# One block for the input projection and the block compression of a two-layer hybrid decode step

## The edit

Both phases become one block. The `cmp` branch is turned ahead of the gate matmuls, whose result goes to another PSUM bank. The gates' bias and sigmoid and the small copies move into the compression's loop. `w1` for K is loaded and copied in two parts, ahead of the table `pe_cmp` and of `w1` for V, and GpSimd makes the copy of V. Twelve pages of the second half are loaded by SyncE's queue during the units; eight more are issued by ScalarE at the seam, and SyncE issues the last twelve behind the gates. The low part is written over the raw weights, so that a raw buffer comes free only with its unit's matmuls (`proj_done` in place of `low_done`). Buffers of the compression lie elsewhere, so that chunks 0 to 2 wait for no gate matmul and chunk 3 does.

```diff
-        high, low = sb("pw_high", [P, SLOTS, KT, P], F32R), sb("pw_low", [P, SLOTS, KT, P], F32R)
+        high = sb("pw_high", [P, SLOTS, KT, P], F32R)
+        low_parts = nc.alloc_sbuf_tensor_at("pw_low", [P, RAWS, KT, P], F32R, offset=cst["raw_at"])
...
                 if u >= RAWS:
-                    sp.wait_ge(low_done, u - RAWS + 1)
+                    sp.wait_ge(proj_done, u - RAWS + 1)
...
-                for m in range(LATE + 2 * (u - SPREAD0), min(LATE + 2 * (u - SPREAD0) + 2, 32)):
-                    if u >= SPREAD0:
-                        first_page(sp, m)
-            sp.wait_ge(low_done, NU - RAWS + 1)
+                for n in range(2 * (u - SPREAD0), 2 * (u - SPREAD0) + 2):
+                    if 0 <= n < ROW_UNIT - LATE:
+                        first_page(sp, LATE + n)
+                    elif 0 <= n < ROW_UNIT - LATE + ROW_UNIT - ROW_SHARE[2]:
+                        second_page(sp, ROW_SHARE[2] + n - (ROW_UNIT - LATE))
+            sp.wait_ge(proj_done, NU - RAWS + 1)
             sp.dma_start(raw[:, NU % RAWS, :, 0:48], W[:, :, 2560:2608]).then_inc(w_in[NU % RAWS], 16)
             sp.wait_ge(rope_done, len(ROPED))
             for m in range(LATE):
                 first_page(sp, m)
...
+            turn(2)
             pe.wait_ge(w_in[NU % RAWS], arrived(NU))
-            pe.wait_ge(raw_done, NU - 1)
             for t in range(NT):
                 for k in range(KT):
-                    ins = nc.tensor.matmul(ps[0:ROWS[t], 0, t * 48:(t + 1) * 48], xT[:, k, t * P:t * P + ROWS[t]],
+                    ins = nc.tensor.matmul(ps[0:ROWS[t], 5, t * 48:(t + 1) * 48], xT[:, k, t * P:t * P + ROWS[t]],
                                            raw[:, NU % RAWS, k, 0:48], start=(k == 0), stop=(k == KT - 1))
             ins.then_inc(gate_mm, 1)
-            turn(2)
...
-            pool.wait_ge(cst["w1_in"][0], 16)
-            nc.gpsimd.tensor_copy(w1[64:P, 0], w1[0:64, 0]).then_inc(cst["w1_twice"][0], 1)
+            for part in range(2):
+                pool.wait_ge(cst["w1_in"][part], 16)
+                nc.gpsimd.tensor_copy(half_w1(w1[64:P, 0], part), half_w1(w1[0:64, 0], part)).then_inc(cst["w1_twice"][0], 1)
+            pool.wait_ge(cst["w1_in"][2], 16)
+            nc.gpsimd.tensor_copy(w1[64:P, 1], w1[0:64, 1]).then_inc(cst["w1_twice"][1], 1)
...
+            first["sync"](sp)
+            sp.wait_ge(first["nat_done"], 3 * len(ROWS))
+            sp.wait_ge(first["kv_out"], 16 * 8)
+            sp.wait_ge(first["gate_pre"], 2)
+            sp.wait_ge(first["gate_done"], 2)
+            load_part(sp, 1, 0)
+            first["store_natural"](sp, 2)
...
+            first["scalar"](act)
+            act.wait_ge(first["kv_out"], 16 * 8)
+            act.wait_ge(first["vec_turned"], 1)
+            load_part(act, 1, 1)
             for n in range(len(UN)):
                 for j in BY_ACT:
                     flatten(act, nc.scalar.copy, n, j, flat_act)
+                    if n == 0 and j == BY_ACT[0]:
+                        first["gate_sigmoid"](act)
...
                 if n == 0:
-                    load_part(act, 1, 1)
-                    act.wait_ge(cst["w1_in"][1], 16)
-                    nc.scalar.copy(w1[64:P, 1], w1[0:64, 1]).then_inc(cst["w1_twice"][1], 1)
...
+            elif k == 3:
+                eng.wait_ge(first["xT_saved"], 16)
+                eng.wait_ge(first["gate_mm"], 1)
```

More of the change, by code:

```diff
@@ L105, in row_pages, with projection @@
             for m in range(ROW_SHARE[by], ROW_SHARE[by + 1])]
-def phase_project(nc, io, ps, xT, X, S, cst):
+def projection(nc, io, ps, xT, X, S, cst, ctx):
     RAWS, SLOTS = RAW, 3
@@ L120, in phase_project @@
     NATURAL = {QT + 6: 0, QT + 10: 1}
-    with ExitStack() as ctx:
+    if True:
         def sb(name, shape, dt=F32):
@@ L154, in phase_project, with half_w1, low @@
         xT_saved = sem("xT_saved")
-        block = ctx.enter_context(nc.Block())
+        def half_w1(w, part):
+            return w.rearrange("l (f d) e -> l f d e", f=2)[:, :, 16 * part:16 * part + 16, :]
+        def low(u):
+            return low_parts[:, u % RAWS]
         def x_bank(n):
@@ L201, in first_page, with second_page, on_sync @@
                          .rearrange("n t x -> (n t) x")).then_inc(cst["rows0_in"], 16)
-        @block.sync
-        def _(sp):
+        def second_page(sp, m):
+            page = sp.value_load(pt[0:1, m:m + 1], min_val=0, max_val=N_POOL - 1)
+            sp.dma_start(S["rows1"][:, m].rearrange("p g d -> p (g d)"),
+                         io["cache_cmp"][0].rearrange("n t a g d -> n t a (g d)")[bass.ds(page, 1), :, 1, :]
+                         .rearrange("n t x -> (n t) x")).then_inc(cst["rows1_in"], 16)
+        def on_sync(sp):
             sp.dma_start(cst["ident"][:], io["ident_tab"]).then_inc(cst["in"], 16)
@@ L237, in _, with store_natural, on_gpsimd @@
             S["next_pages"][0] = row_pages(sp, S, 0, 0)
[L238 to L252, removed]
+            for br in range(2):
+                store_natural(sp, br)
+        def store_natural(sp, br):
+            name = BR[br]
+            sp.wait_ge(nat_act, 2 * (br + 1))
+            sp.wait_ge(nat_dve, 3 * (br + 1))
+            done = cst["cmp_out"] if name == "cmp" else kv_out
+            for a, src in enumerate(natural(br)):
+                o = io["new_%s_p" % name][0, 0, :, a].rearrange("(t p) g d -> p t (g d)", p=P)
+                sp.dma_start(o, src[:, 0:TILES, :]).then_inc(done, 16)
+                o = io["new_%s_s" % name][0, :, WIN - 1 if name == "win" else 0, a].rearrange("b g d -> b (g d)")
+                sp.dma_start(o, src[0:NB, TILES, :]).then_inc(done, 16)
+        def on_gpsimd(pool):
             pool.dma_start(pt[:], io["page_table"].rearrange("b p -> (b p)").unsqueeze(0)).then_inc(pt_in, 16)
@@ L258, in take_low @@
                 pool.wait_ge(high_done, u + 1)
-                nc.gpsimd.tensor_tensor(low[:, u % SLOTS], raw[:, u % RAWS], high[:, u % SLOTS].bitcast(F32),
+                nc.gpsimd.tensor_tensor(low(u), raw[:, u % RAWS], high[:, u % SLOTS].bitcast(F32),
                                         ALU.subtract).then_inc(low_done, 1)
@@ L284, in _, with on_tensor @@
             pool.wait_ge(pt_in, 16)
-            S["next_pages"][2] = row_pages(pool, S, 0, 2)
-            pool.wait_ge(cst["w1_in"][0], 16)
-            nc.gpsimd.tensor_copy(w1[64:P, 0], w1[0:64, 0]).then_inc(cst["w1_twice"][0], 1)
-        @block.tensor
-        def _(pe):
+            S["next_pages"][2] = row_pages(pool, S, 1, 2)
+            for part in range(2):
[3 more added lines that the diff above has]
+            nc.gpsimd.tensor_copy(w1[64:P, 1], w1[0:64, 1]).then_inc(cst["w1_twice"][1], 1)
+        def on_tensor(pe):
             pe.wait_ge(cst["in"], cst["n"])
@@ L336, in _ @@
                         nc.tensor.matmul(out, high[:, u % SLOTS, k, :], X[1][:, k, c], start=False, stop=False)
-                        ins = nc.tensor.matmul(out, low[:, u % SLOTS, k, :], X[0][:, k, c], start=False,
+                        ins = nc.tensor.matmul(out, low(u)[:, k, :], X[0][:, k, c], start=False,
                                                stop=(k == KT - 1))
@@ L341, in _, with on_scalar @@
                     turn(NATURAL[u])
+            turn(2)
             pe.wait_ge(w_in[NU % RAWS], arrived(NU))
-            pe.wait_ge(raw_done, NU - 1)
             for t in range(NT):
                 for k in range(KT):
-                    ins = nc.tensor.matmul(ps[0:ROWS[t], 0, t * 48:(t + 1) * 48], xT[:, k, t * P:t * P + ROWS[t]],
+                    ins = nc.tensor.matmul(ps[0:ROWS[t], 5, t * 48:(t + 1) * 48], xT[:, k, t * P:t * P + ROWS[t]],
                                            raw[:, NU % RAWS, k, 0:48], start=(k == 0), stop=(k == KT - 1))
             ins.then_inc(gate_mm, 1)
-            turn(2)
-        @block.scalar
-        def _(act):
+            pe.wait_ge(nat_act, 2 * 3)
+            pe.wait_ge(nat_dve, 3 * 3)
+        def on_scalar(act):
             def round_high(u):
@@ L394, in _, with gate_sigmoid @@
                     swap_halves(ROPED.index(u))
[L395 to L401, removed]
+                if u == QT:
+                    act.wait_ge(pt_in, 16)
+                    S["next_pages"][1] = []
+                if QT <= u < QT + ROW_SHARE[2] - ROW_SHARE[1]:
+                    m = ROW_SHARE[1] + u - QT
+                    S["next_pages"][1].append(act.value_load(pt[0:1, m:m + 1], min_val=0, max_val=N_POOL - 1))
+            for part in range(2):
+                act.dma_start(half_w1(w1[0:64, 0], part), half_w1(io["nsa_w_cmp1"][0, :, 0], part))\
+                    .then_inc(cst["w1_in"][part], 16)
+            naturals(2)
+            for hf in range(2):
+                act.dma_start(S["pe_cmp"][64 * hf:64 * hf + 64], io["nsa_pe_cmp"][0]).then_inc(cst["rows0_in"], 16)
+            act.dma_start(w1[0:64, 1], io["nsa_w_cmp1"][0, :, 1]).then_inc(cst["w1_in"][2], 16)
+        def gate_sigmoid(act):
```

(101 more changed lines are left out.)

## The program it belongs to

```python
def nsa_project(x, pos, w_in, b_gate):
    proj = x @ w_in                                  # 520 x 1024 @ 1024 x 2608
    q = proj[..., :NSA_Q_COLS]                       # 1024 columns
    # three branches (cmp, slc, win) of 512 columns; rope on q and on the K of slc and win
    gates = jax.nn.sigmoid(proj[..., NSA_GATE_OFF:] + b_gate)     # the last 48 columns
    ...

def compress_blocks(rows, pe, w1, w2):               # cache pages, and the prompt's cmp branch
    blk = rows[:, :nb * CMP_BLK].reshape(B, nb, CMP_BLK, 2, NSA_KV_HEADS, NSA_HEAD_DIM)
    h = jax.nn.silu(jnp.einsum('bnlcgd,lcde->bncge', blk + pe[:, :, None, :], w1))
    return jnp.einsum('bncge,cef->bncgf', h, w2)
```

## Baseline

| what | us |
|---|---|
| median of three runs | 1692.07 |
| the profiled execution's own time | 1695.22 |
| its span in the trace | 1693.1 |
| last projection matmul begins | 141.34 |
| compression block's first matmul | 162.35 |
| last page-load wait of the compression's VectorE ends | 265.24 |
| last matmul group of the compression begins | 276.27 |

### One profiled run, no edit

One profiled execution on the slowest core, in us unless ns is written; L12 is line 12 of the kernel. 1 busy time (PEld: TensorE's weight loads), 2 busy tenths in 40 slices (PEclk: granted clock), 3 DMA queues, 4 the chain that ended last, 5 costly groups with the idle time before them and its releaser, 6 DMA issues. The chain is left out here.

```text
span 1693.1 us, 35309 instructions
## 1 busy us (share of the span) xinstructions
PE 1569.7 (93%) x13616; PEld 1387.4 (82%) x13616; DVE 761.2 (45%) x1454; ACT 642.5 (38%) x1213; POOL 735.3 (43%) x516
## 2 busy tenths in 40 slices
PE   7998676998889899999999999998989999999997
PEld 7998555666666698999999999986668999999997
DVE  3413556565556585222232275156658432233335
ACT  5732333455545345322222234146435521222222
POOL 6642563333356456443343437222145744434420
PEclk9997797899999899999999999999899999999999
DMA  9436894365465344533343214235223423223211
GB/s 260 128 96 174 278 306 141 111 186 166 136 192 162 120 128 155 156 112 114 111 125 95 80 51 123 56 98 157 80 87 101 125 88 100 81 88 106 80 33 51
DMA packets 295070, 213.29 MB, mean 126 GB/s; under 512 B 33876, under 2 KB 287368, under 8 KB 294264
## 3 DMA queue, kind: packets, MB, share of 16 engines
q1 hardware_dynamic: 277448, 178.86, 35.4%
q0 software_dynamic: 8464, 22.61, 4.3%
q10 hardware_dynamic: 8992, 9.57, 2.0%
HBM read 198.79 MB, written 20.55 MB: 130 GB/s over the span
## 5 line engine op out<-in xcount | busy, mean ns | idle before, releaser
L1828 POOL TENSOR_TENSOR w_own_t<-w_raw,w_own_t 128x1024 fp32r<-128x1024 f32 (+1 forms) x82 | 192.7, 2354 | 195.1 <-ACT w_own_t L1959 184.2
L1650 PE MATMUL ps<-x_parts,w_own_t 128*128 128x512 f32 x464 | 165.0, 396 | 2.1 <-POOL w_own_t L1828 2.1
L1828 POOL TENSOR_TENSOR w_low_ahead<-w_raw,w_high_ahead 128x1024 fp32r<-128x1024 f32 (+1 forms) x40 | 94.3, 2361 | 134.7 <-ACT w_high_ahead L1959 98.2
L1940 PE MATMUL ps<-x_parts,w_own_t 128*128 128x264 f32 x464 | 132.1, 285 | 0.0
L1942 PE MATMUL ps<-x_parts,w_own_t 128*128 128x264 f32 x464 | 131.7, 284 | 0.0
L1941 PE MATMUL ps<-x_parts,w_own_t 128*128 128x264 f32 x464 | 131.7, 284 | 0.0
L1652 PE MATMUL ps<-x_parts,w_own_t 128*128 128x256 f32 x464 | 130.0, 280 | 0.0
L1959 ACT CAST w_own_t<-w_raw 128x1024 fp32r<-128x1024 f32 (+1 forms) x82 | 83.7, 1024 | 92.8 <-PE ps L1942 75.4
L2129 DVE TENSOR_REDUCE whole_t<-ps 128x256 f32<-128x512 f32 x44 | 30.4, 690 | 181.2 <-PE ps L1652 181.2
L1190 POOL TENSOR_TENSOR e<-e,rg 128x1024 f32<-128x1024 f32 (+3 forms) x48 | 66.9, 1394 | 103.1 <-DVE rg L1460 102.6
L797 PE MATMUL ps<-flat,w 64*64 64x128 f32 (+1 forms) x2048 | 74.8, 305 | 36.7 <-ACT flat L576 10.7
(11 more groups left out here) (451 smaller groups left out, 4786.1 us busy)
## 6 DMA issues: line engine op xcount, KB each, us to landing
w_raw<-in_ffn_w_gu SPq DMA_DIRECT2D x88, 512.0 KB, 3.8
pages<-in_cache_slc SPq DMA_DIRECT2D x192, 128.0 KB
rows<-in_cache_cmp SPq DMA_DIRECT2D x116, 128.0 KB, 4.5
w_raw<-in_ffn_w_down SPq DMA_DIRECT2D x32, 448.0 KB, 3.6
w_raw<-in_gla_w_in SPq DMA_DIRECT2D x24, 512.0 KB, 3.7
rows<-in_cache_cmp POOLq DMA_DIRECT2D x84, 128.0 KB, 6.2
pages<-in_cache_slc POOLq DMA_DIRECT2D x64, 128.0 KB, 2.8
w_raw<-in_ffn_w_down SPq DMA_DIRECT2D x16, 512.0 KB, 4.0
```

What stands on the lines that cost most here:

```text
L1650: nc.tensor.matmul(bank[:, 0:2 * FOLD].rearrange("p (a n) -> p a n", a=2), high, parts[2][:, :, at, 0:FOLD], start=(k == 0), stop=False)
L1828: nc.gpsimd.tensor_tensor(low(u)[:, 0:k], raw[:, u % RAW, 0:k], high(u)[:, 0:k].bitcast(F32), ALU.subtract).then_inc(low_done, 1)
L1940: nc.tensor.matmul(psum(i), high(u)[:, k, :], a[0][:, at, c], start=(k == 0), stop=False)
```

## Forecast, written ahead of the run

It took TensorE's work to bound the seam and page loads to set the pace from there to 265 us; both counts, earlier second half and DMA bytes, gave about 9 us: 1692 - 9 = 1683 us, range 1677 to 1688 us.

## Timing with the edit

The edit cost 0.76% of the run time.

The changed kernel took 1707.97 us (median of six runs, 1702.21 to 1710.29) beside 1691.87 us before: a ratio of 1.0076 with a 95% interval of 1.0054 to 1.0097, or about 13 us by the ratio and 16 us by the medians. The profiled execution took 1710.29 us over a span of 1708.6 us.

What follows compares the result with a forecast made beforehand.

Steps and rivals of the forecast that it cites:

- The second half starts near 171 us: Second half of the compression: start near 171 us, before at 179.85 us, its last twelve pages waiting for the gates' sigmoid.
- The late pages begin some 15 us later: SyncE's queue: seventeen late pages, 18.2 us of issuing, begin some 15 us later; stores behind them reach into the seam.
- The first compression matmul some 4 us earlier: Behind the projection: first compression matmul some 4 us earlier, near 158.5 us, chunks flattened beside the 11.7 us gate matmuls.
- The seam has slack: Seam and page loads: 2.6 MB, 8.9 us at 294 GB/s, leave the saturated stretch; about 9 us gained and kept.
- The way to slower: Later projection units: weights 1 us late for each of 16, 16 us against 9, giving 1699 us; chance of slower 0.04.

Runs made afterwards that it cites:

- both edits: The changed kernel with late pages issued behind the last units' weights and ScalarE's chunks and sigmoid ahead of its pages: 1690.57 us, ratio 0.9977.

## Looking back

### Why the prediction was wrong

The main cause: the stores of the `slc` and `win` branches were issued 15.6 us later, and ScalarE, in its own order, put its wait for them ahead of chunk 2 (one of the eight pieces into which a half is flattened for TensorE) and of the gates' sigmoid. With eleven of the seventeen late page loads, which SyncE issues ahead of these stores, moved ahead of the gate weights in its queue, and nothing else, the kernel went from a ratio of 1.0076 to one of 0.9972. With the stores left late and only ScalarE's chunks and sigmoid put ahead of its wait for them, it went to 0.9987.

- **The second half starts near 171 us instead of 179.85 us, with twenty pages landed and twelve waiting for the gates' sigmoid.** This step failed: it started at 191.31 us. The prediction named the wait for the sigmoid, but no term of its sum has what stands ahead of the sigmoid on ScalarE. The gate matmuls ended near 154.7 us; the sigmoid stands behind chunk 2, which stands behind eight page issues and eight register loads (8.7 us), which stand behind the stores. It ran at 173.28 us, and the eight pages that were to have landed were issued only from 160.87 us on. With ScalarE's chunks and sigmoid alone put ahead of its pages, the sigmoid ran at 155.60 us.
- **The late pages begin some 15 us later, and the stores behind them reach into the seam between projection and compression.** Right in kind and in size (15.1 us), but given no price in the sum. It was named as something that takes back some of the gain; in fact work of ScalarE, SyncE, GpSimd and TensorE hung on it in one chain, and it cost more than the whole gain.
- **The first compression matmul some 4 us earlier, as chunks are flattened beside the gate matmuls.** Right in kind, and more than forecast: it came 7.7 us earlier (154.66 against 162.35 us). Before, TensorE had gone through the transposes of the `cmp` branch and 5.04 us of waiting for the first chunk behind the gate matmuls; now it went on at once. The gate matmuls themselves took 9.1 us instead of 11.7 us, which was not forecast.
- **The seam has slack, and the page loads behind it set the pace, so that about 9 us are gained and kept.** This came out in one trace only. With the late pages moved, the half started at 172.70 us, the DMA engines were busy for 0.95 of the time from there to VectorE's last wait for pages, and the last copy of the compression began at 267.84 us, 9.6 us sooner than before the change. With ScalarE's order turned alone that copy began 3.1 us sooner. With both edits the half started 8.6 us sooner than before, but the copy began only 1.6 us sooner, and the DMA engines were busy for 0.89 of the time from the half's start to VectorE's last wait for pages. So an earlier start was not always kept. By their ratios the three kernels gained 0.28%, 0.13% and 0.23%, at most 4.7 us of the 9 us forecast; the 0.13% has an interval that reaches past no gain.
- **The way to slower: raw buffers held to the end of their unit's matmuls starve TensorE of weights.** The hold was indeed the start of the trouble, but not in that way. The last projection matmul started at 141.22 us against 141.34 us, so the units ended no later. The hold worked through what stands behind a weight load in the same queue: the gate weights were issued 16.8 us later, and the late pages and the stores with them.

The Trainium skill, "DMA: Bandwidth & Descriptors", section "Anatomy of one DMA — SWDGE (gpsimd) path", says that DMA engines do not wait on semaphores, and that such a wait sits on the issuing sequencer before dispatch. The trace agrees, for SyncE's queue: it stood still for 18.1 us at its wait for ScalarE's sigmoid, and from 162.3 to 180 us the DMA engines were busy for only 0.42 of the time while page loads were still to be issued.

The kernel with the late pages moved gained 0.28% by its runs and 0.8% of span in its profiled execution (1679.8 us against 1693.1 us). That execution was the fastest of its ten, at 1681.5 us, and part of the gap goes with TensorE's granted clock, which was 0.969 over this span and 0.963 over that of the kernel before. Among 29 runs of the kernel before, the one with the lowest clock, 0.958, took 1701.66 us, and the one with the highest, 0.969, took 1688.93 us. So some of the 9.6 us may be luck of that execution. What stays open is why the earlier start was kept there and not with both edits, and which of the two delayed pieces, chunk 2 or the sigmoid, cost more: no run moved one without the other.

### What to carry to other kernels

When a buffer's release is moved, follow not only the load that refills it but everything behind that load in the same queue, up to the first wait of a compute engine for one of those transfers. When two phases are merged, list each engine's new order and ask of each wait what stands behind it: a wait for a transfer that nothing urgent needs must not stand ahead of work that TensorE and another queue wait for. A delay that is noticed needs its price along that whole chain, before it is called small.

### What the runs showed of the hardware

A register load of a page number costs about as much as the page's issue. On SyncE seventeen pages with their register loads took 18.38 us, 1.08 us each; on ScalarE eight issues without them took 4.25 us, 0.53 us each, and the eight register loads behind them 4.44 us (165.12 to 169.56 us, a gap in which the trace shows no wait), 0.56 us each. Twelve on SyncE held the stores back for 7.1 us (140.80 to 147.86 us), 0.59 us each; with the stores put ahead of them, the first store followed the last page at once (139.72 us, behind pages that ended at 139.62 us).

The gate matmuls, 80 in both kernels, took 11.72 us before, at a granted clock of 0.66 over just these matmuls, and 9.10 us in the changed kernel, at 0.86. In both traces they began at the full level (2.4 GHz, granted clock 1.00) and ended at half of it (1.2 GHz, 0.50): before, the clock stood at half by 146 us, in the changed kernel by 153 us. At the full level some 16 of them began in 1.5 us, at half 9. Before, they followed the projection's matmuls without a gap; in the changed kernel they followed the transposes of the `cmp` branch, with gaps of 0.4 to 0.7 us ahead of and between these.
